# The input of a fused RG-LRU, attention and expert block: three DMAs of x made one, and seven products of zeros in place of five

### What does this kernel compute?

```python
xn = rmsnorm(h, norm_mix_g)                      # h = x: (512, 1024) float32
proj = xn @ w_in + b_in                          # 1024 -> 5632
lru_x, lru_g, q, k, v, g_lru, g_attn = split(proj)
y_lru = rglru_branch(lru_x, lru_g, ...)          # conv over 4, gates, scan over all tokens
y_attn = sliding_window_attention(...)           # window of 128
merged = sigmoid(g_lru) * (y_lru @ w_o_lru) + sigmoid(g_attn) * (y_attn @ w_o_attn)
h = h + merged @ w_out
hn = rmsnorm(h, norm_ffn_g)
h = h + peer_ffn(hn, ...)   # 8 heads choose 16 of 16384 experts each: rows of u, dots, gelu, rows of v
```

### What does the change do?

The three DMAs of `ib` (blocks 0 to 2, 3 to 5, and 6 and 7) become one of the whole, 2 MB, with one semaphore. Per partition the source and the destination are then one piece of 16 KB, where they were two of 6 KB and one of 4 KB. ScalarE waits for all of it before its first x_hi, where it waited for each part. `X_PARTS` and `X_ENDS` go. The products of zeros ahead of the first tile are seven and were five.

```diff
-        x_loaded = [sem(f"x_loaded{part}") for part in range(len(X_PARTS))]
+        x_loaded = sem("x_loaded")
...
-                    for part, ks in enumerate(X_PARTS):
-                        sp.dma_start(ib[:, ks, :], x_t[:, ks, :]).then_inc(x_loaded[part], 16)
+                    sp.dma_start(ib[:], x_t).then_inc(x_loaded, 16)
...
             act.wait_ge(vec_loaded, 16)
+            act.wait_ge(x_loaded, 16)
             for k in range(KB):
-                if k in X_ENDS:
-                    act.wait_ge(x_loaded[X_ENDS[k]], 16)
                 a(x_hi[:, k, :], ib[:, k, :], ACT.Copy, scale=col("g_mix", k)).then_inc(x_hi_ready, 1)
...
-            for _ in range(5):
+            for _ in range(7):
                 mm(bank[7][:], zeros[:, 0:P], zeros, start=True, stop=True)
             first_tile()
```

More of the change, by code:

```diff
@@ L95 @@
 LANES = 8
-X_PARTS = [slice(0, 3), slice(3, 6), slice(6, KB)]
-X_ENDS = {part.start: n for n, part in enumerate(X_PARTS)}
 ROW_STEPS = (64, 32, 16, 8, 4, 2)
@@ L291, in build @@
             sem("w_hi_ready"), sem("w_lo_ready"), sem("x_hi_ready"), sem("x_lo_ready"))
-        x_loaded = [sem(f"x_loaded{part}") for part in range(len(X_PARTS))]
-        vec_loaded, mat_loaded, row_loaded = sem("vec_loaded"), sem("mat_loaded"), sem("row_loaded")
+        x_loaded, vec_loaded, mat_loaded, row_loaded = sem("x_loaded"), sem("vec_loaded"), sem("mat_loaded"), sem("row_loaded")
         real_loaded, real_mm, carried_ready = sem("real_loaded"), sem("real_mm"), sem("carried_ready")
```

### Where does the old version spend its time?

One profiled execution on the slowest core, in us unless ns is written; L12 is line 12 of the kernel. 1 busy time (PEld: TensorE's weight loads), 2 busy tenths in 40 slices (PEclk: granted clock), 3 DMA queues, 4 the chain that ended last, 5 costly groups with the idle time before them and its releaser, 6 DMA issues.

```text
span 370.7 us, 3669 instructions; the slowest of 8 cores (365.7 to 370.7 us)
## 1 busy us (share of the span) xinstructions
PE 240.4 (65%) x1246; PEld 111.1 (30%) x1246; DVE 224.8 (61%) x516; ACT 107.0 (29%) x170; POOL 144.4 (39%) x139
## 2 busy tenths in 40 slices
PE   7799999999999799942614613605507209219096
PEld 2475555565633457830101101101001001002031
DVE  2777597959899525777664068573099570460740
ACT  2723589596689313441100001100001100000000
POOL 1001000000000000687576576676476675675840
PEclk9799999999999899985975865955957857757769
DMA  7999999998999999999999999999999999999993
GB/s 164 350 322 355 369 381 327 339 305 272 281 332 324 339 338 320 324 316 330 333 313 313 331 314 337 309 325 321 323 293 324 328 335 322 312 315 321 322 339 125
DMA packets 32148, 117.20 MB, mean 316 GB/s; under 512 B 3704, under 2 KB 3962, under 8 KB 31872
## 3 DMA queue, kind: packets, MB, share of 16 engines
q0 software_dynamic: 18720, 68.49, 56.7%
q1 hardware_dynamic: 13408, 48.46, 39.6%
HBM read 115.33 MB, written 0.26 MB: 312 GB/s over the span
## 4 chain that ended last, share of the span: by engine, by line
DMA 40%; PE 30%; issue 12%; POOL 9%; ACT 4%; DVE 2%; POOLq 0%; SPq 0%; DVEq 0%; ACTq 0%
DMA ring<-v_emb,expert 11%; DMA rows_early<-v_emb,expert 10%; PE bank L1188 7%; DMA rows_in<-u_emb,expert 7%; PE bank L1210 6%; POOL rows_in L451 5%; DMA rows_in<-v_emb,expert 4%; DMA rows_rout<-u_emb,expert 3%; PE bank L1164 3%; PE bank L1326 3%; DMA ib<-x_t 3%; DMA ring<-u_emb,expert 2%; PE bank L1199 2%; PE bank L1223 2%; POOL ring L451 2%
## 5 line engine op out<-in xcount | busy, mean ns | idle before, releaser
L451 POOL DMA_INDIRECT rows_in<-u_emb,expert x21 | 21.0, 999 | 115.7 <-DVE expert L1019 106.9
L1430 PE MATMUL bank<-ring,w_sel 128*64 128x512 f32 x100 | 32.4, 775 | 46.5 <-DVE w_sel L1121 26.0
L1107 DVE CUSTOM_DVE_ANT_0 ring<-ring,x_wide 128x1024 f32<-128x1024 f32 x26 | 31.9, 1226 | 45.3 <-DMA ring<-u_emb,expert 44.6
L622 ACT ACTIVATE acts<-dots 128x8 f32<-128x8 f32 x8 | 1.7, 210 | 157.3 <-DVEq L1110 157.3
L1430 PE MATMUL bank<-rows_early,w_sel 128*64 128x512 f32 x64 | 19.9, 719 | 33.8 <-DVE w_sel L1121 28.7
L1430 PE MATMUL bank<-rows_in,w_sel 128*64 128x512 f32 x76 | 21.7, 700 | 28.8 <-DMA rows_in<-v_emb,expert 17.6
L1107 DVE CUSTOM_DVE_ANT_0 rows_in<-rows_in,x_wide 128x1024 f32<-128x1024 f32 x21 | 25.7, 1225 | 14.4 <-DMA rows_in<-u_emb,expert 14.3
L451 POOL DMA_INDIRECT ring<-u_emb,expert x26 | 24.4, 938 | 23.2 <-issue 8.7
L451 POOL DMA_INDIRECT ring<-v_emb,expert x25 | 29.2, 1166 | 9.1 <-issue 7.9
L1210 PE MATMUL bank<-ring,xg_near 128*64 128x512 f32 x128 | 29.2, 599 | 0.0
L1430 PEld LDWEIGHTS bank<-ring,w_sel 128*64 128x64 f32 x100 | 7.1, 166 | 70.9 <-DVE w_sel L1121 42.1
(11 more groups left out here) (268 smaller groups left out, 477.4 us busy)
## 6 DMA issues: line engine op xcount, KB each, us to landing
ring<-slabs SPq DMA_DIRECT2D x75, 512.0 KB, 15.8
rows_early<-slabs SPq DMA_DIRECT2D x8, 512.0 KB, 10.7
ib<-x_t SPq DMA_DIRECT2D x2, 768.0 KB, 9.8
keys<-sub_keys SPq DMA_DIRECT2D x1, 1024.0 KB, 11.0
row<-row POOLq DMA_DIRECT2D x1, 672.0 KB, 7.6
ib<-x_t SPq DMA_DIRECT2D x1, 512.0 KB, 12.3
gw<-gates_w SPq DMA_DIRECT2D x1, 512.0 KB, 17.3
rows_wide<-slabs SPq DMA_DIRECT2D x1, 512.0 KB, 7.7
```

The costliest lines, as they stand in the source:

```text
L451: pool.indirect_dma_start(rows_of(i), None, (u_emb, v_emb)[table], bass.IndirectOffsetOnAxis(expert[:, r, GROUPS * h2 + g:GROUPS * h2 + g ...
L1107: v.tensor_tensor_reduce(slot, slot, x_wide[:], 1.0, 0.0, ALU.mult, ALU.add, dots[:, batch % 2, g:g + 1]).then_inc(dot_done, 1)
L1430: last = mm(bank[OUT_BANK][OWN * h:OWN * (h + 1), :], w_sel[:, batch % 2, g, :], rows_of(i)[:, HALF * h:HALF * (h + 1)], start=(batch == 0 ...
```

### What were the times without the change?

| | us |
|---|---|
| three runs | 369.6, 371.69, 372.97 |
| median | 371.69 |
| profiled execution, its time | 372.57 |
| its span, slowest core (5) | 370.7 |
| spans of the eight cores | 365.7 to 370.7 |
| TensorE busy | 240.4 (65%) |
| VectorE busy | 224.8 (61%) |
| ScalarE busy | 107.0 (29%) |
| GpSimd busy | 144.4 (39%) |

### What was predicted before the run?

One chain (x lands, ScalarE and VectorE split, TensorE runs tiles) was taken to set the end. Splitting ending 2.3 to 3.1 us later, with the half clock uncertain, was taken as +2.7 us: 374.4 us, range 371.2 to 378.0 us.

### Faster or slower?

Slower: a run takes 1.3% more time than it did.

| | before | after |
|---|---|---|
| median, us (runs) | 371.95 (6) | 376.65 (6) |
| ratio, 95% interval | 1 | 1.0129 (1.0088 to 1.0169) |
| profiled execution, its time, us | 372.57 | 375.59 |
| spans of the eight cores, us | 365.7 to 370.7, mean 368.6 | 369.5 to 373.8, mean 372.0 |

The kernel became slower by 1.3%: 0.0129 x 371.95 is 4.8 us, with 3.3 to 6.3 us as the interval. In some executions the cores of a die run slower than the others whatever the kernel, and ratios here leave those out, so a ratio need not be that of two medians.

A forecast was written before the change was run, and what follows sets the result against it.

The forecast's parts named there:

- Where the loss would sit: Ahead of TensorE's second tile: one chain sets the end, so what is lost there reaches the end nearly whole.
- The landing: DMA of x: all there at 14.4 us on core 5, 15.4 us on core 3, half a microsecond sooner.
- The splits: ScalarE and VectorE after landing: eight splits take 5.1 us, ending 2.3 to 3.1 us later on cores 3 and 5.
- the size of the sum: Whole kernel: later splitting of 2.3 to 3.1 us, with the half clock uncertain, taken as +2.7 us.
- The clock: TensorE before the first tile: half clock likely after longer idling; partly hidden on core 5, up to 2 us elsewhere.
- The strongest way to the other side: DMA of x: 16 KB pieces land 3 us sooner, near 12 us; TensorE at full clock; 371 us or little under.
- the prediction's end for them: TensorE's zeros ahead of the first tile: two more at about 0.86 us each, ending near 10.2 us, off the path.

### Why the prediction came near in time and too low in size

**The main cause.** The change made the kernel 1.3% slower (4.8 us, interval 3.3 to 6.3 us) because ScalarE now waits for all of x before it splits the first block. With the three DMAs kept and only this wait added, to a kernel with seven products of zeros, the ratio to the kernel before went from 0.998 to 1.012, and the second tile started at 23.6 instead of 19.0 us. Neither of the other two parts shows a cost of its own: the two further products alone gave 0.998, and the one DMA lands 0.6 us sooner.

**Where the loss would sit: right.** The forecast was that one chain sets the end (x lands, blocks are split, the first tile closes, TensorE runs on), so that what is lost ahead of the second tile reaches the end nearly whole. On the mean of the cores the second tile came 3.9 us later, the first gather 2.9 us, the span 3.4 us. In three other kernels the delay of the second tile against before stands beside that of the whole by the ratio: -0.1 and -0.7 us with two further products alone, +2.7 and +2.8 us with one DMA and twelve products of zeros, +4.5 and +4.4 us with three DMAs and one wait for all of them.

**The landing: right.** Forecast half a microsecond sooner than the last of the parts; 0.6 us was measured on the mean of the cores (0.8 and 1.5 us on the two cores, 5 and 3, that the forecast named). With three DMAs and one wait, the first split starts 0.65 us later than with one DMA, which is the same gain seen from the other side. "DMA: Bandwidth & Descriptors" of the Trainium skill, under "Rules for kernel authors", advises at least 1 MiB per DMA for bandwidth, and also to issue early and wait late so that the fixed setup overlaps with compute. The two rules pull apart in this place, and the runs price them: 0.6 us for the larger DMA, about seven times as much for working while it lands.

**The splits: near, but read on two late cores.** Eight splits in a row were forecast to take 5.1 us and took 5.0 us. From cores 3 and 5 the end of the splitting was forecast 2.3 and 3.1 us later. It came 1.7 us later on core 3 (last x_lo) and 2.9 us later on core 5 (ScalarE's last), while on cores 1, 2 and 6, where x had come early before, the last x_lo started 3.9 to 5.4 us later. The mean of the eight is 3.1 us.

**The step that failed: the size of the sum.** The forecast added only +2.7 us, for a time of 374.4 us and a chance of 0.61 for within 1%; 376.65 us is inside its range of 371.2 to 378.0 us, but the change is outside 1%. Two terms were too small. The later end of the splitting is 3.1 us on the mean of the cores, not 2.7. And for TensorE behind the last x_lo the sum held nothing, though it named the half clock. From the start of the last x_lo to the second tile it took 2.9 us before the change and 3.65 us after it, 0.7 us more. At the full clock this stretch takes 2.1 us with parts (five cores of the kernel with three DMAs and seven products) and 2.3 us with one DMA (and twelve products): TensorE's own lag, four products a block from the fifth block on in 0.91 us against 0.66 us for a split, is in both and grows by only 0.2 us. By this the half clock is the other 0.5 us. Its stretch was over by 16 us on four of seven cores before the change, and lasts beyond the start of the last x_lo on most cores now.

Before, the parts let TensorE work through the early blocks while the last were still landing. What that overlap is worth shows best at equal clock and equal landing. With three DMAs and seven products, five cores kept the full clock, had x at 14.04 us on the mean, and began the second tile at 17.7 us. With one DMA and twelve products all eight cores kept the clock, had x at 14.04 us too, and began it at 21.85 us. That is 4.1 us (the five cores are those that kept the clock, so a little of it may be selection).

**The clock: right that it would fall, wrong in what it adds.** The forecast took the half clock in the first tile as likely, partly hidden on the slowest core and up to 2 us elsewhere, and added nothing for it. It fell on all eight cores (seven before). Twelve products of zeros, which bridge the wait, kept it at 1.00, gave back 1.3 us between the first split and the second tile, and brought the ratio from 1.0129 to 1.0076 (interval 1.0043 to 1.011). With the clock kept, 2.7 of the 3.9 us at the second tile remain, and 2.8 us by the ratio. So the clock is the smaller part of the loss, and since the kernel before paid it on most cores as well, only a part of that 1.3 us is the change's own. "TensorE: Matmul & The Clock Gate" of the Trainium skill tells in Part 1 of a 1.2 GHz state after idling and 2.4 GHz when busy; the traces agree, with 0.50 granted on core 5 after 4.63 us without work, and products 0.43 us apart at 0.50 against 0.23 us at 1.00.

**The strongest way to the other side** was that x lands 3 us sooner through its long pieces. It landed 0.6 us sooner, and TensorE met the half clock on all cores.

**What stays open.** The ratio gives 4.8 us where the profiled executions differ by 3.0 us in time and 3.4 us in mean span. The executions behind the ratios suggest why: the mean span of the eight cores was 365.0 to 367.3 us in 18 executions of the kernel before (366.4 us on the mean), so its profiled one, at 368.6 us, was a late one, and 3.9 us at the second tile may be too little. In five executions of the changed kernel it was 371.9 to 372.8 us (372.2 us). Against 366.4 us that is +5.9 us, beside -0.5 us for the two further products alone, +2.9 us for one DMA with twelve products and +4.7 us for three DMAs with one wait (three executions). The changed kernel was timed in an earlier round than these others; whether the 1.2 us between it and the kernel that only waits comes from the one DMA, from its products or from the rounds, no run shows.

### What carries over to other kernels?

Cutting a load in parts pays by what can be worked off while the rest lands, here some 4 us for 2 MB in three parts, and a single large DMA gives back only a fraction of it. When a stage is fed by a chain of engines, sum it with the engine that has the most work per block at each point (here at the full clock ScalarE for blocks 0 to 3 and TensorE from block 4 on; at the half clock, with products 0.43 us apart, TensorE at every block), and read all cores: the slowest core before need not be the one that tells what a change costs. Work that is to keep TensorE's clock has to be sized by the wait that it bridges: with one DMA, seven products of zeros in all left 4.1 to 5.2 us idle and the clock fell on all eight cores, twelve left at most 2.0 us and it stayed.

### What did the runs show of the hardware that was not expected?

The granted clock can be wrong at the start of a record. On core 5 after the change the weight loads of the zeros are 0.85 us apart up to 6.81 us and 0.43 us apart from 7.30 us on, though the clock is shown as 1.00 in all of 1 to 7 us:

```profile
5.10 0.34 PEld L1225 LDWEIGHTS bank<-hn 128*128 128x128 f32 x1 [0.52 <-issue]
5.96 0.34 PEld L1225 LDWEIGHTS bank<-hn 128*128 128x128 f32 x1 [0.52 <-issue]
...
7.73 0.19 PEld L1225 LDWEIGHTS bank<-hn 128*128 128x128 f32 x1 [0.24 <-issue]
8.16 0.19 PEld L1225 LDWEIGHTS bank<-hn 128*128 128x128 f32 x1 [0.24 <-issue]
```

So the first products ran at the lower level. That is also why seven products of zeros took 7.7 to 9.3 us by core, and the prediction's end for them, 10.2 us, held only on the mean.

The clock is also lost without long idling. With three DMAs and seven products, core 5 had zeros until 9.45 us and its first product of the tile at 11.18 us, 1.7 us later, and yet ran at 0.50 from 12 to 18 us; core 4 of the same execution, with 0.9 us between the two, never fell.

A second stretch at the half clock comes and goes behind the front part. The 64 products of the recurrence's output projection (the o_lru slabs) start over 9.6 us at the full clock and over 11.0 us with a stretch at the half clock in it, as in the longest of core 7 before the change, 634 ns; after it the longest is 430 ns:

```profile
L1326 PE MATMUL bank<-rows_early,y_t x64: 379/379/634, 117.9 to 129.0; 128*64 128x256 f32 x64
```

```profile
L1321 PE MATMUL bank<-rows_early,y_t x64: 379/379/430, 122.4 to 132.0; 128*64 128x256 f32 x64
```

It was there on five cores before and on one after, and on two to four cores in the other kernels with one DMA or one wait, so it seems to follow no part of the change. In these two profiles the 64 products start 3.65 us later after the change and their last starts 2.9 us later, on the mean of the cores; that is most of why the delay shrank from 3.9 us at the second tile to 2.9 us at the first gather.
